# FFN 1's input product by blocks: seven products of sums in place of eight

### Which function is being tuned?

```
def _swiglu(xm, w_in, w_out):
    a, u = jnp.split(xm @ w_in, 2, axis=-1)
    return (jax.nn.silu(a) * u) @ w_out

x = x + 0.5 * ml[:, 2] * _swiglu(_modulate(_rms(x, ffn1_norm[l]), ml[:, 0], ml[:, 1]), ffn1_w_in[l], ffn1_w_out[l])
h = h + 0.5 * mc[2] * _swiglu(_modulate(_rms(h, ffn1_norm[l]), mc[0], mc[1]), ffn1_w_in[l], ffn1_w_out[l])
```

### What was edited?

The in tile's product is written as a 2 x 2 by 2 x 2 block product: the 1024 inputs in two halves of four row blocks, the weights in columns a and u, the 768 tokens in two halves of 384. It is then computed with seven block products (P1 to P7) of sums of blocks instead of eight block products. Each is 4 row blocks x 3 = 12 matmuls of 384 columns, 84 for a tile.

- The token side of the seven (`FXH`, `FXL`: "forms", 128 x 1536 each) is made once at the start, by `act_norm1` and `dve_norm1`.
- The weight side is made for each tile. P1, P2 and P4 take a block as it is; P5, P6, P3 and P7 take a sum, made on DVE from 512 + 512 columns (`dve_sum1`). Each of the seven is then split by ACT (`act_high1`) and DVE (`dve_low1`), 512 columns at a time, into one of seven operand places (`NOP = 7`). A place is free once the product made seven places earlier is done.
- The seven results are put together: ACT copies P1 out of PSUM into `T_U`, and DVE makes seven additions out of PSUM (`joined`), which give a and u of both token halves. SiLU is applied in SBUF, and then come two multiplications and, as before, the high part on ACT and the low part on POOL.
- Groups are now `(4, 4, 4, 4, 4, 2)`. An out tile's weights are split in parts of two row blocks (512 columns).
- The `MV` units stand at other places, `UNITS1` per tile: in groups 0 and 1 one in each in tile and each even out tile, in groups 2 to 4 two and one in turn, in the last group one in each in tile and in the first two out tiles.
- The masks (`CSTS` beyond `rmF`) are loaded at the end of FFN 1, since their memory holds `T_U` and `T_V` until then.
- `split_lo` of the first weight tile no longer stands ahead of `w.wait_ge(*rowP.at("T"))` in `dve_start`.

The core of the diff, with the ACT and DVE lists of an in tile (the parts of the loops for `kind == "in"`):

```diff
-GR1 = (6, 6, 5, 5)
+GR1 = (4, 4, 4, 4, 4, 2)
...
-        split_lo(e, w, f1_first[0], f1_half)
         w.wait_ge(*rowP.at("T"))
...
+    PLAIN = {"P1": (0, 0), "P2": (4, 0), "P4": (4, 128)}
+    def order1(j):
+        return ("P1", "P2", "P5", "P6", "P7", "P3", "P4") if j else ("P1", "P2", "P5", "P7", "P3", "P6", "P4")
...
+    def emptied1(w, x):
+        i = PLACE1[x] - NOP
+        if i >= 0:
+            kind, n, q, *_ = PARTS1[i]
+            if kind == "in":
+                w.wait_ge(*f1P.at(n, q))
+            else:
+                w.wait_ge(*dnP.at("f1", n, 2 * q + 1, 1))
...
+    def sp_ffn1(e, w):
+        def get(tile):
+            load(e, w, tile[4], (f1V, "weight low", parts1(tile)[-1]))
...
+        for i in range(len(F1.tiles)):
+            for c in range(FIRST1[i], FIRST1[i] + UNITS1[i]):
...
+                load(e, w, (name, u, 2048), (mvV, c, 1, nv - 1))
+            if i + 2 < len(F1.tiles):
+                get(F1.tiles[i + 2])
...
+    def act_ffn1(e, w):
+                high(*after[0:1])
+                w.wait_ge(*f1P.at(j, "P1"))
+                e.activation(T_U[j % 2], banks("f1", j, "P1")[:, 0:HALF], ACT.Copy).then_inc(*f1A.of("copied", j, "P1"))
+                high(*after[1:3])
+                w.wait_ge(*f1V.at("combined", j, "C11"))
+                e.activation(T_W, T_W, ACT.Silu).then_inc(*siluA.of("f1", j, 0))
+                high(*after[3:5])
+                w.wait_ge(*f1V.at("combined", j, "C12"))
+                e.activation(T_V, T_V, ACT.Silu).then_inc(*siluA.of("f1", j, 1))
+                high(*after[5:6])
+                act_high_hid(e, w, j, 1)
+                high(*after[6:7])
+                act_high_hid(e, w, j, 0)
...
+    def dve_ffn1(e, w):
+                low(*after[0:1])
+                added("P5")
+                units(u[1:])
+                w.wait_ge(*f1A.at("copied", j, "P1"))
+                joined("P2", "C11", T_W, t_u)
+                low(*after[1:2])
+                added("P6")
+                low(*after[2:3])
+                joined("P6", "U2", t_u, t_u)
+                joined("P5", "V", T_V, t_u)
+                units(u[0:1])
+                added("P7")
+                joined("P7", "C22", T_Y, T_V)
+                joined("P7", "U3", t_u, t_u)
+                added("P3")
+                low(*after[3:4])
+                joined("P3", "C12", T_V, T_V)
+                low(*after[4:5])
+                e.tensor_tensor(T_V, T_V, T_Y, ALU.mult).then_inc(*gateV.of("f1", j, 1))
+                low(*after[5:6])
+                joined("P4", "C21", t_u, t_u, ALU.subtract)
+                e.tensor_tensor(T_W, T_W, t_u, ALU.mult).then_inc(*gateV.of("f1", j, 0))
+                low(*after[6:7])
```

More of the change, by code:

```diff
@@ L982, in act_norm3 @@
                          bias=shift[:, k:k + 1]).then_inc(*nhA.of(name, k))
[L985 to L992, removed]
     def act_then(e, w, F, q):
@@ new lines, in build, with place, raw1 @@
+    FIRST1 = [sum(UNITS1[:i]) for i in range(len(UNITS1))]
+    assert sum(UNITS1) == len(MV) and max(GR1) == 4
+    f1P, f1A, f1V = sig("f1_product"), sig("f1_act"), sig("f1_dve")
+    def place(x):
+        return PLACE1[x] % NOP
+    def emptied1(w, x):
[4 more added lines that the diff above has]
+                w.wait_ge(*f1P.at(n, q))
+            else:
+                w.wait_ge(*dnP.at("f1", n, 2 * q + 1, 1))
+    def raw1(x):
+        kind, j, P, *_ = x
+        if kind == "in":
+            if P not in PLAIN:
+                return rows(OPF[place(x)], 4)
+            k, c = PLAIN[P]
+            return rows(weight(("f1i", j, 2048))[0], KT)[:, k:k + 4, c:c + 128]
+        g = GR1[j]
+        c = x[3]
+        return weight(("f1o", 4 * j + P, 256 * g))[0][:, 512 * c:512 * c + 512]
@@ new lines, in here1, with shaped, act_high1 @@
+    def here1(w, x):
+        kind, j, P, *_ = x
+        w.wait_ge(*weight(("f1i", j, 2048) if kind == "in" else ("f1o", 4 * j + P, 256 * GR1[j]))[1])
+    def shaped(z, x):
+        return rows(z[place(x)], 4) if x[0] == "in" else z[place(x)]
+    def act_high1(e, w, x):
+        if x[0] == "in" and x[2] not in PLAIN:
+            w.wait_ge(*f1V.at("weight sum", x))
+        else:
+            here1(w, x)
+            emptied1(w, x)
+        e.activation(shaped(OPH, x), raw1(x), ACT.Copy).then_inc(*f1A.of("weight high", x))
@@ new lines, in dve_low1, with dve_sum1 @@
+    def dve_low1(e, w, x):
+        w.wait_ge(*f1A.at("weight high", x))
+        e.tensor_tensor(shaped(OPL, x), raw1(x), shaped(OPH, x).bitcast(F32), ALU.subtract).then_inc(*f1V.of("weight low", x))
+    def dve_sum1(e, w, j, P):
+        x = ("in", j, P)
+        v = rows(weight(("f1i", j, 2048))[0], KT)
+        a11, a12, a21, a22 = v[:, 0:4, 0:128], v[:, 4:8, 0:128], v[:, 0:4, 128:256], v[:, 4:8, 128:256]
+        here1(w, x)
+        emptied1(w, x)
+        if P == "P5":
+            a, b, op = a21, a22, ALU.add
+        elif P == "P6":
+            w.wait_ge(*f1V.at("weight sum", ("in", j, "P5")))
+            a, b, op = raw1(("in", j, "P5")), a11, ALU.subtract
+        elif P == "P3":
+            w.wait_ge(*f1V.at("weight sum", ("in", j, "P6")))
+            a, b, op = a12, raw1(("in", j, "P6")), ALU.subtract
+        else:
+            a, b, op = a11, a21, ALU.subtract
+        e.tensor_tensor(raw1(x), a, b, op).then_inc(*f1V.of("weight sum", x))
@@ L1272, in act_ffn1, with act_high_hid @@
+    def act_high_hid(e, w, j, half):
+        hh_, hl_ = f1_hid
+        n = next(i for i in range(len(GR1)) if j < sum(GR1[:i + 1]))
+        q = j - sum(GR1[:n])
+        if n:
+            w.wait_ge(*dnP.at("f1", n - 1, 7, 1))
+        w.wait_ge(*gateV.at("f1", j, half))
+        e.activation(hh_[:, q, HALF * half:HALF * half + HALF], T_V if half else T_W, ACT.Copy).then_inc(*hidA.of("f1", j, half))
+    def act_ffn1(e, w):
+        act_norm1(e, w)
         w.wait_ge(*cbL[0].at("c"))
@@ L1279, in dve_ffn1 @@
+        for key in HGK[0:2]:
+            split_hi1(e, w, key, hg_hi)
+        act_then(e, w, F1, 3)
+    MV_TILE = 1 + next(i for i in range(len(UNITS1)) if FIRST1[i] + UNITS1[i] > MV_CTX)
     def dve_ffn1(e, w):
         w.wait_ge(*setup.at("a1c"))
[L1281 to L1286, removed]
```

374 lines of the change are left out of this document (315 added, 59 removed).

### Where does the old version spend its time?

The page is one execution under the profiler, slowest core; times in us unless marked ns, Lnnn a source line. Parts: engine busy times, 40 slices in busy tenths (PEclk is TensorE's granted clock), DMA queues, the critical chain, the costliest instruction groups (busy, mean ns, idle before and its releaser), DMA issues.

```text
span 2727.5 us, 33127 instructions
## 1 busy us (share of the span) xinstructions
PE 2590.7 (95%) x13572; PEld 2212.9 (81%) x13572; DVE 1542.6 (57%) x2399; ACT 1010.8 (37%) x1476; POOL 496.5 (18%) x476
## 2 busy tenths in 40 slices
PE   6999999999999989999999999999989788999998
PEld 3999999998899987966788778888758565788886
DVE  4774454547888877457642366355454665543444
ACT  4312111125665663124432243232332346443343
POOL 0100000004756653000000001010010451020110
PEclk8999999999999999999999999999989989999999
DMA  7344444423121112120132233233224422222221
GB/s 290 151 189 186 165 193 168 182 73 116 66 76 56 70 74 77 36 93 1 47 124 93 92 105 132 109 124 130 109 88 123 115 55 85 108 100 100 102 87 45
DMA packets 58407, 295.64 MB, mean 108 GB/s; under 512 B 14737, under 2 KB 19985, under 8 KB 30225
## 3 DMA queue, kind: packets, MB, share of 16 engines
q1 hardware_dynamic: 57104, 283.57, 28.9%
q10 hardware_dynamic: 1152, 9.96, 0.9%
HBM read 271.75 MB, written 20.71 MB: 107 GB/s over the span
## 4 chain that ended last, share of the span: by engine, by line
PE 83%; DVE 8%; ACT 4%; POOL 2%; issue 2%; DMA 1%; SPq 0%; DVEq 0%; another core or an unknown queue 0%; ACTq 0%; POOLq 0%
PE ps L314 82%; POOL rp L3045 1%; POOL x L1486 1%; POOL x L1485 1%; DVE wl L940 0%; DMA x<-in_x 0%; PE ps L3201 0%; DVE wl L924 0%; ACT q L693 0%; DVE nb L2093 0%; DVE q L701 0%; DVE gr L2107 0%; DVE t L969 0%; DVE hd L1614 0%; ACT L689 0%
## 5 line engine op out<-in xcount | busy, mean ns | idle before, releaser
L314 PE MATMUL ps<-xs,wh 128*128 128x384 f32 (+1 forms) x2816 | 798.0, 364 | 17.1 <-DVE xs L974 16.1
L314 PEld LDWEIGHTS ps<-xs,wh 128*128 128x128 f32 x2816 | 522.2, 189 | 75.3 <-issue 18.9
L314 PE MATMUL ps<-xs,wl 128*128 128x384 f32 (+1 forms) x1408 | 512.0, 364 | 0.0
L314 PE MATMUL ps<-h,wh 128*128 128x384 f32 (+1 forms) x1408 | 395.4, 362 | 0.0
L924 DVE TENSOR_TENSOR wl<-w,wh 128x2048 fp32r<-128x2048 f32 (+4 forms) x114 | 244.1, 2143 | 237.8 <-ACT wh L918 237.6
L918 ACT ACTIVATE wh<-w 128x2048 fp32r<-128x2048 f32 (+4 forms) x114 | 204.5, 1795 | 296.9 <-PE ps L314 260.2
L314 PEld LDWEIGHTS ps<-xs,wl 128*128 128x128 f32 x1408 | 266.5, 189 | 28.1
L314 PEld LDWEIGHTS ps<-h,wh 128*128 128x128 f32 x1408 | 259.2, 188 | 27.3
L314 PE MATMUL ps<-h,wl 128*128 128x384 f32 (+1 forms) x704 | 254.5, 362 | 0.0
L314 PE MATMUL ps<-x1h,wl 128*128 128x512 f32 x584 | 231.4, 396 | 0.0
L1174 POOL TENSOR_TENSOR h<-t,h 128x384 fp32r<-128x384 f32 (+1 forms) x66 | 77.6, 1176 | 844.2 <-ACT h L1076 844.2
(11 more groups left out here) (514 smaller groups left out, 4680.6 us busy)
## 6 DMA issues: line engine op xcount, KB each, us to landing
w<-in_adat SPq DMA_DIRECT2D x52, 1024.0 KB, 5.1
w<-in_f1i SPq DMA_DIRECT2D x22, 1024.0 KB, 6.6
w<-in_f2i SPq DMA_DIRECT2D x22, 1024.0 KB, 4.9
w<-in_f3i SPq DMA_DIRECT2D x22, 1024.0 KB, 4.8
s_tables<-t ACTq DMA_DIRECT2D x4, 2368.0 KB, 8.6
w<-in_ada SPq DMA_DIRECT2D x8, 1024.0 KB, 10.0
w<-in_whf SPq DMA_DIRECT2D x8, 1024.0 KB, 4.8
w<-in_whqg SPq DMA_DIRECT2D x8, 1024.0 KB, 4.8
```

Source lines behind the costliest of these rows:

```text
L314: return e.matmul(out, l, r, start=st, stop=sp)
```

### How fast was the old version?

| what | value |
|---|---|
| median of three runs | 2729.84 us |
| the profiled execution | 2729.33 us |
| its span, first to last instruction | 2727.5 us |
| mean granted TensorE clock | 0.974 of full speed |
| PE busy | 2590.7 us (95%) |
| DVE busy | 1542.6 us (57%) |
| ACT busy | 1010.8 us (37%) |
| POOL busy | 496.5 us (18%) |

### What happened to the run time?

Change in run time: +1.1%.

| | before | after |
|---|---|---|
| median of four runs each | 2729.38 us (2728.48 to 2730.51) | 2759.36 us (2756.44 to 2763.11) |
| profiled execution | 2729.33 us | 2756.44 us |
| its span | 2727.5 us | 2754.6 us |
| mean granted TensorE clock | 0.974 | 0.965 |

The kernel is slower: a ratio of 1.011, 95% interval 1.0093 to 1.0128, or 30 us between the medians and 27 between the profiled executions. Forecast were 2756 us and a range of 2713 to 2784.

A forecast was written before the change was run, and what follows sets the result against it. DVE's list was taken to outgrow PE's in FFN 1: 36.9 us of stalls, 15.1 at the end and 6 for POOL, less 31.7 gained, is 26 slower. Added to 2729.3, this gave 2756 us, range 2713 to 2784.

The forecast's parts named there:

- DVE's prices: FFN 1: 512-column split or sum 0.61 us, PSUM addition 0.48, modulation pass 1.15; heavy in tile 16.4 against PE's 14.5.
- The start: FFN 1's first tile: DVE's 36.4 us of work makes the second tile start at 91.5 us, 11.9 later than before.
- PE's stalls: FFN 1 in all groups: PE waits for late DVE splits and before out tiles' last k-steps, 36.9 us in sum.
- 3 x 7 us or so: Sign to look for: DVE's idle time before modulation units, waiting on their load, in groups 2 to 4.
- the last group and the tail: End of FFN 1: PE stalls 0.8 us; DVE ends 18.0 us behind PE instead of 2.9, 15.1 lost.
- the clock: Rival, chance 0.12: PE's clock falls at stalls over 3 us, about 8 of them; +20 us, 2776 us.
- POOL, a term too small: FFN 1: POOL's subtractions delay DVE by 0.36 us once a tile in 18 late tiles, 6 us.
- POOL, a reading that was wrong: Earlier trace: a scan's 0.36 us delay, below POOL's operation times, taken as showing less than a full lock's price.
- My rival's price for the lock: Rival, chance 0.12: DVE and POOL exclude each other, 44 subtractions each stop DVE most of 1.02 us; +20, 2776 us.
- the stalls of groups 2 to 4: Middle of FFN 1: second units' loads come late, DVE idles, PE stalls 6.4 + 8.7 + 8.7 = 23.8 us.
- My walk: DVE's FFN 1 list followed in order, each step at the later of DVE's previous end and its release.

The follow-up runs named there:

- e2: Changed kernel with each modulation pass run over 16 of its 1024 columns, loads and waits kept: 2710.95 us, 0.9933 of the kernel before.
- e10: Changed kernel with units swapped and levelled, hidden low parts on DVE, and DVE's mixer splits behind FFN 1's last scaled additions: 2715.24 us, 0.9951 of the kernel before.
- e7: Changed kernel with the hidden low parts (44 subtractions of 384 columns) on DVE in place of POOL: 2746.44 us, 1.0066 of the kernel before.
- e12: e10 with the first tile's four weight sums on POOL in place of DVE: 2715.58 us, 0.9952 of the kernel before.

### Why was the prediction right?

Its answer, "slower, since DVE's list becomes longer than PE's", is what e2 shows. Term by term:

- **DVE's prices.** 0.61 for 512 columns and 0.48 for an addition were forecast; 0.60 and 0.46 were measured, and a pass is 1.15 as forecast.
- **The start.** P1 at 57.3, P2 at 64.4, P5 at 78.4 and the second tile at 91.5 were forecast; they came at 55.8, 63.3, 77.2 and 89.9.
- **PE's stalls.** 36.9 us were forecast, and PE is idle for 36.1 between 89.9 and 632.8. The groups differ: 7.0, 4.0, 4.7, 6.9, 6.3 and 7.1 against 8.2, 4.1, 6.4, 8.7, 8.7 and 0.8. The places are those forecast: P6, the first out tile's last k-step, and in groups 2 to 4 behind the second unit. DVE's waits for its load, 18.3 us, against "3 x 7 us or so".
- **The step that failed in size: the last group and the tail.** PE waits 1.6, 1.5 and 4.0 us in the last group, not 0.8, since its out tiles wait for DVE's splits; in return DVE ends 9.7 us behind PE's last product, not 18.0. The sum of the two is 17 where I had 19. e10 shows what was avoidable in it: 6.9 us of splits in front of the last additions.
- **The step left out: the clock.** I gave it 0.12 as a rival that decides above stalls of 3 us. It fell behind shorter ones, too. With 2820 matmuls PE was busy for 506.9 us, against 487.3 at full clock, 19.6 us more. By the trace some 13 of these are the clock's (89 matmuls that step 0.32 us in place of 0.17); the rest is mainly at the edges of the 22 stalls, where the last matmul before one counts with 0.34 us, not with its step of 0.17. But where DVE sets the pace a slower PE only shortens its own next gap, so that this sum and the 36.1 idle are not two separate losses on the path: together they are the 55.7 us by which DVE's list holds PE back. How much the clock alone costs was not tried. As an estimate it is 10 us at most from 95 to 600 us, since DVE's own waits for PE come to 10 us there.
- **POOL, a term too small.** Forecast: once a tile, 0.36 us, 6 us in all. Measured: in most tiles twice, 0.40 and 0.36. Over the changed kernel's FFN 1, 38 DVE instructions last 15.6 us longer beside POOL than alone; e7 won 13 by taking this away together with a wait, and added 0.94 us of work a tile for it.
- **POOL, a reading that was wrong.** I read the earlier trace rows as a price below a lock's, since 0.36 us is less than the POOL operation's 0.83. But that operation ends at 664.79, and the scan beside it starts at 664.29: only 0.50 us were left, and 0.36 is most of them. The rule of the Trainium skill ("SBUF — State Buffer", Who interferes with whom), an exclusive lock, agrees with this trace: DVE's 0.36, 0.57 and 0.72 us of delay stand against 0.50, 0.71 and 0.86 us that were left of POOL's instruction when DVE's began. My rival's price for the lock, nearly 1.02 us for each of 44 subtractions and 20 us on top, was too high, for the same reason.

The sum, 26, came near 30 because terms too high (the stalls of groups 2 to 4, the tail, the start) and too low (POOL, the last group, the clock) cancel in part. My walk had PE's last product at 578.8 + 36.9 = 615.7 us, and it came at 632.8. By the trace, up to DVE's last addition, it is -33.3 (89.9 + 487.3 against 610.5) + 36.1 idle + 19.6 busy for longer + 6.8 at the end (9.7 against 2.9), 29.2 us; 29.1 were measured. POOL's share is within the idle time there, so that against 36.9 + 6 us of mine stand 55.7, and 6.8 against my 15.1 at the end. The mechanism was right; that the sum was only 4 us off was partly luck.

### What carries over to other kernels?

A trick that saves the bound engine 8% of its matmuls is worth what the next engine's list allows. Price the second engine's list instruction by instruction for the heaviest tile, not for the mean: here a heavy tile was 17.2 against 14.5 us, and levelling alone gave back 19 us, although the sums over a group were nearly equal (92 and 91, my estimate). When a change makes two engines equal, the order of their lists can be worth more than the change: here the same work with units levelled, the low parts moved off POOL and the splits behind the additions went from 30 us slower to 14 us faster than before. And look in a ring of buffers at which load gets the slot that frees last, and put its reader latest.

### What did the runs show of the hardware?

The granted clock fell behind stalls of 1.8 to 2.9 us in a PE that was otherwise full, and not behind all of them. PE's timeline in the changed kernel; a matmul of 384 columns steps 0.17 us at the higher level (2.4 GHz) and 0.32 at the lower (1.2 GHz):

```profile
98.11 0.41 PE L314 MATMUL ps<-fh,oh 128*128 128x384 f32 x1 [1.80 <-DVE ol L1308]
98.36 0.33 PE L314 MATMUL ps<-fl,oh 128*128 128x384 f32 x1
98.53 0.33 PE L314 MATMUL ps<-fh,ol 128*128 128x384 f32 x1
...
99.12 0.52 PE L314 MATMUL ps<-fh,ol 128*128 128x384 f32 x1
99.44 0.52 PE L314 MATMUL ps<-fh,oh 128*128 128x384 f32 x1
```

Windows of 4 us behind four stalls, of 1.80, 2.74, 2.36 and 2.06 us:

```profile
98.10:102.10 4.00, 3.99 (x15) 4.00 (x16) 3.97 (x7) 2.52 (x6) 1.01 (x1) 0.61 0.00 0
328.80:332.80 4.00, 3.95 (x23) 3.98 (x24) 3.97 (x7) 2.48 (x5) 1.01 (x1) 1.00 0.00 0
132.50:136.50 4.00, 4.00 (x14) 4.00 (x15) 3.97 (x7) 2.54 (x6) 1.01 (x1) 0.57 0.01 4
150.90:154.90 4.00, 3.96 (x23) 3.96 (x24) 4.00 (x7) 1.97 (x4) 0.00 (x0) 1.00 0.41 139
```

PE executed 14 or 15 matmuls where the clock fell and 23 where it stayed. The longest of the four left it alone. So a fall can't be told from the length of a stall; what decides stays open here.

DVE and POOL exclude each other where both of DVE's inputs are in SBUF; they do not share. In the changed kernel, DVE first and then POOL, and POOL first and then DVE:

```profile
148.52 0.56 DVE L1592 TENSOR_TENSOR yt<-yt,cst 128x384 f32<-128x384 f32 x1
148.66 1.28 POOL L1635 TENSOR_TENSOR h<-cst,h 128x384 fp32r<-128x384 f32 x1 [10.98 <-ACT h L1474]
...
149.90 0.99 POOL L1635 TENSOR_TENSOR h<-yt,h 128x384 fp32r<-128x384 f32 x1
150.19 1.26 DVE L1308 TENSOR_TENSOR ol<-w,oh 128x512 fp32r<-128x512 f32 x1 [1.11 <-ACT oh L1303]
```

The one that starts first keeps its length (0.56; 0.99), and the other one is longer (1.28 for POOL's 1.01; 1.26 for DVE's 0.69). In 38 cases of the changed kernel DVE's instruction starts 0.15 to 0.52 us behind POOL's, and it always ends at the same distance from POOL's end, 0.55 us for 512 columns and 0.41 for 384. What it loses is what is left of POOL's instruction, less 0.14 us. The same in e12, where POOL makes the first tile's sums, beside e10, where POOL is idle there (POOL and DVE of e12, then DVE of e10):

```profile
48.48 1.25 POOL L1328 TENSOR_TENSOR of<-w,sparef 128x512 f32<-128x512 f32 x1
48.51 1.33 DVE L807 SCALAR_TENSOR_TENSOR small<-small,vec 128x8 f32<-128x8 f32 x2
```
```profile
49.67 0.24 DVE L807 SCALAR_TENSOR_TENSOR small<-small,vec 128x8 f32<-128x8 f32 x2
```

Two DVE instructions of eight columns each last 1.09 us longer together beside a POOL instruction of 1.25. With an input of DVE's in PSUM neither is delayed: the addition at 215.73 in the changed kernel lasts 0.55 us beside POOL's 215.80, as everywhere, and POOL's keeps its 1.01; the next DVE instruction, with both inputs from SBUF, takes 0.91.

```profile
215.73 0.55 DVE L1548 TENSOR_TENSOR cst<-cst,ps 128x384 f32<-128x384 f32 x1
```
